# Taking the forget-gate logits in plain float32 on four 32-column tiles, one step behind each x unit

### What is the reference?

```python
h = _rmsnorm(x, norm_g)                      # (1, 512, 2048)
proj = einsum('bsd,dn->bsn', h, w_in)        # w_in: 2048 x (3*1024 + 8 + 3*1024)
q, k, v, f_logit, z_attn, x_lru, z_lru = split(proj, SPLITS)
log_f = log_sigmoid(f_logit + b_f)           # (1, 512, 8)
c = cumsum(log_f)                            # enters the attention logits
...
attn = _rmsnorm(attn, attn_norm_g) * silu(z_attn)
u = _causal_depthwise_conv(x_lru, conv_w, conv_b)
lru = _rmsnorm(_rg_lru(u, ...), lru_norm_g) * silu(z_lru)
y = _rmsnorm(x + concat([attn, lru]) @ w_out, final_norm_g)
```

### What was edited?

`wf_g`, the gate weights times the norm gain, replaces the split weights `wf_hl`. The logits are taken from the unit `x s` as it landed, in plain float32. `f_step(s)` makes four matmuls of 256 columns: two blocks of rows times two halves of the tokens, each on 32 columns of the array of its own and so on 32 partitions of bank 7 of its own. `f_step(0)` and `f_step(1)` stand behind step XA 1, the others behind their own step. The slot of a unit `x s` may be loaded again only once its gate step is done. VectorE scales the four pieces into `f_rows`, and `fold_f` adds the two blocks in the product that turns the logits. The owner's sum moves from bank 7 to bank 5.

```diff
@@ -245,12 +245,12 @@
         ident = own("ident", [P, P])
         ones = own("ones", [P, P])
         pair = own("pair", [P, P])
-        fold_f = own("fold_f", [2 * NH, NH])
+        fold_f = own("fold_f", [P, 2, NH])
         head_of_row = own("head_of_row", [NH, P])
         param = own("param", [P, N_PARAM])
         wf_raw = own("wf_raw", [P, KC, NH])
-        wf_hl = own("wf_hl", [P, KC, 2 * NH], F32R)
-        f_rows = own("f_rows", [2 * NH, S])
+        wf_g = own("wf_g", [P, KC, NH])
+        f_rows = own("f_rows", [P, S // 2])
         neg_c = own("neg_c", [NH, S])
         sp_in, sp_e, sp_s, sp_s2, sp_q, softp = (
             own(name, [P, SP_COLS]) for name in ("sp_in", "sp_e", "sp_s", "sp_s2", "sp_q", "softp"))
...
@@ -382,6 +382,7 @@
                     if UNITS[BEFORE[n]][0] == "x":
 
                         sp.wait_ge(sq_made, 2 * UNITS[BEFORE[n]][1] + 2)
+                        sp.wait_ge(f_stepped, UNITS[BEFORE[n]][1] + 1)
                 elif AT_MID <= SLOT[n] < AT_LATE:
 
                     sp.wait_ge(*used(("XB", 7)))
...
@@ -450,6 +451,17 @@
                     mm = nc.tensor.transpose(bank[:, b, c * P:(c + 1) * P], src[:, c * P:(c + 1) * P], ident[:])
                 mm.then_inc(done, 1)
 
+            def f_step(s):
+
+                n = AT["x", s]
+                for kk in range(2):
+                    for half in range(2):
+                        c = 2 * kk + half
+                        at = kk * S + half * S // 2
+                        mm = nc.tensor.matmul(bank[32 * c:32 * c + NH, 7, 0:S // 2], wf_g[:, 2 * s + kk, :],
+                                              raw(n)[:, at:at + S // 2], start=s == 0, stop=s == 7)
+                mm.then_inc(f_stepped, 1)
+
             def gate(t, which, b):
 
                 g = 2 * t + which
...
@@ -471,23 +483,20 @@
                     pe.wait_ge(consts_made, 1)
                     pe.wait_ge(sq_added, KC)
                     nc.tensor.matmul(bank[:, 6, :], ones[:], sq_sum[:], start=True, stop=True).then_inc(x_summed, 1)
+                if s >= 1:
+                    if s == 1:
+                        pe.wait_ge(wf_ready, 1)
+                        f_step(0)
+                    f_step(s)
                 if s == 5:
 
                     pe.wait_ge(consts_made, 1)
                     pe.wait_ge(own_squared, 1)
-                    nc.tensor.matmul(bank[:, 7, 0:2], pair[:], rstd_own[:].broadcast_to([P, 2]), start=True, stop=True
+                    nc.tensor.matmul(bank[:, 5, 0:2], pair[:], rstd_own[:].broadcast_to([P, 2]), start=True, stop=True
                                      ).then_inc(own_summed, 1)
                 for _, i in OWN_A[s]:
                     own_step("Q", i, 4)
 
-
-            pe.wait_ge(own_var, 1)
-            pe.wait_ge(wf_ready, 1)
-            for k in range(KC):
-                nc.tensor.matmul(bank[0:2 * NH, 7, :], wf_hl[:, k, :], xT_hi[:, k, :], start=k == 0, stop=False)
-                mm = nc.tensor.matmul(bank[0:2 * NH, 7, :], wf_hl[:, k, :], xT_lo[:, k, :], start=False,
-                                      stop=k == KC - 1)
-            mm.then_inc(f_done, 1)
 
             for s in range(8):
                 x_step("XB", s)
...
@@ -499,8 +508,8 @@
                     pe.wait_ge(f_copied, 1)
                     pe.wait_ge(x_var, 1)
                     for t in range(TT):
-                        mm = nc.tensor.matmul(bank[:, 6, t * NH:(t + 1) * NH], f_rows[:, t * P:(t + 1) * P],
-                                              fold_f[:], start=True, stop=True)
+                        mm = nc.tensor.matmul(bank[:, 6, t * NH:(t + 1) * NH], f_rows[:, (t % 2) * P:(t % 2 + 1) * P],
+                                              fold_f[:, t // 2, :], start=True, stop=True)
                     mm.then_inc(f_turned, 1)
                 if s == 4:
...
@@ -736,9 +745,6 @@
 
             def early(n):
 
-                if n == 7:
-                    act.wait_ge(wf_loaded, 16)
-                    activate(wf_hl[:, :, 0:NH], wf_raw[:], ACT.Copy).then_inc(wf_hi_ready, 1)
                 if n == 9:
                     act.dma_start(x_res[:].rearrange("p a c -> p (a c)"), args["x_res"]).then_inc(x_own_loaded, 16)
                 if n == 15:
...
@@ -938,7 +944,7 @@
         def _(pool):
             nc.gpsimd.memset(ident[:], 0.0)
             nc.gpsimd.memset(pair[:], 0.0)
-            nc.gpsimd.memset(fold_f[:], 0.0)
+            nc.gpsimd.memset(f_rows[:], 0.0)
             nc.gpsimd.memset(head_of_row[:], 1.0)
             nc.gpsimd.memset(ones_row[:], 1.0)
             nc.gpsimd.memset(ones[:], 1.0).then_inc(zeroed, 1)
...
@@ -955,16 +961,14 @@
 
             diagonal(ident[:], P, 0)
             diagonal(pair[:], P, 0).then_inc(pool_step, 1)
-            diagonal(fold_f[:], NH, 0).then_inc(pool_step, 1)
 
             nc.gpsimd.affine_select(out=head_of_row[:], in_=head_of_row[:], compare_op=ALU.is_ge, fill=0.0, base=0,
                                     pattern=[[1, P]], channel_multiplier=-RUN).then_inc(pool_step, 1)
-            pool.wait_ge(pool_step, 3)
+            pool.wait_ge(pool_step, 2)
             diagonal(pair[:], P, -OWN).then_inc(pool_step, 1)
-            diagonal(fold_f[:], NH, -NH)
             nc.gpsimd.affine_select(out=head_of_row[:], in_=head_of_row[:], compare_op=ALU.is_ge, fill=0.0,
                                     base=RUN - 1, pattern=[[-1, P]], channel_multiplier=RUN).then_inc(pool_step, 1)
-            pool.wait_ge(pool_step, 5)
+            pool.wait_ge(pool_step, 4)
             diagonal(pair[:], P, OWN).then_inc(consts_made, 1)
 
             for k in range(KC):
...
@@ -1114,13 +1118,14 @@
                     nc.vector.tensor_tensor(own_g[:], raw(n).rearrange("p (k o) -> p k o", k=KC),
                                             param[:, V_G:V_G + KC].unsqueeze(2).broadcast_to([P, KC, OWN]), ALU.mult
                                             ).then_inc(own_gained, 1)
-                if n == 10:
-                    dve.wait_ge(wf_hi_ready, 1)
-                    nc.vector.tensor_tensor(wf_hl[:, :, NH:2 * NH], wf_raw[:], wf_hl[:, :, 0:NH].bitcast(F32),
-                                            ALU.subtract).then_inc(wf_ready, 1)
+                if n == AT["own", 0] + 1:
+                    dve.wait_ge(wf_loaded, 16)
+                    nc.vector.tensor_tensor(wf_g[:], wf_raw[:],
+                                            param[:, V_G:V_G + KC].unsqueeze(2).broadcast_to([P, KC, NH]), ALU.mult
+                                            ).then_inc(wf_ready, 1)
                 if n == 22:
                     dve.wait_ge(own_summed, 1)
-                    nc.vector.tensor_scalar(rstd_own[:], bank[:, 7, 0:1], 1.0 / D, EPS, ALU.mult, ALU.add
+                    nc.vector.tensor_scalar(rstd_own[:], bank[:, 5, 0:1], 1.0 / D, EPS, ALU.mult, ALU.add
                                             ).then_inc(own_var, 1)
                 if n == 24:
                     dve.wait_ge(own_std, 1)
...
@@ -1259,9 +1264,16 @@
                 if (kind, i) == ("Q", 11):
                     convolve((0, 1), (2,))
                 if (kind, i) == ("XB", 0):
-                    dve.wait_ge(f_done, 1)
-                    nc.vector.tensor_tensor(f_rows[:], bank[0:2 * NH, 7, :], rstd_x[0:2 * NH, :], ALU.mult
-                                            ).then_inc(f_copied, 1)
+                    dve.wait_ge(f_stepped, 8)
+                    dve.wait_ge(consts_made, 1)
+                    for half in range(2):
+                        nc.vector.tensor_tensor(fold_f[:, half, :], ident[:, 32 * half:32 * half + NH],
+                                                ident[:, 32 * half + 2 * 32:32 * half + 2 * 32 + NH], ALU.add)
+                    for c in range(4):
+                        rows, tokens = slice(32 * c, 32 * c + NH), slice((c % 2) * S // 2, (c % 2 + 1) * S // 2)
+                        ins = nc.vector.tensor_tensor(f_rows[rows, :], bank[rows, 7, 0:S // 2], rstd_x[rows, tokens],
+                                                      ALU.mult)
+                    ins.then_inc(f_copied, 1)
                     convolve((0, 1), (3,))
                 if (kind, i) == ("gA", 0):
                     convolve((2, 3), (1,))
```

More of the change, by code:

```diff
@@ L285, in hybrid_layer @@
         own_gained, own_summed = sem("own_gained"), sem("own_summed")
-        wf_hi_ready, wf_ready = sem("wf_hi_ready"), sem("wf_ready")
+        wf_ready, f_stepped = sem("wf_ready"), sem("f_stepped")
         own_squared, own_var, own_std, own_rstd = (sem(f"own_{s}") for s in ("squared", "var", "std", "rstd"))
@@ L297, in hybrid_layer @@
         q_copied, q_turned, q_ready = (sem(s) for s in ("q_copied", "q_turned", "q_ready"))
-        f_done, f_copied, f_turned, sp_neg, sp_exp, sp_ready, sp_turned, c_ready, bias_done, bias_copied = (
-            sem(s) for s in ("f_done", "f_copied", "f_turned", "sp_neg", "sp_exp", "sp_ready", "sp_turned",
```

(2 more changed lines are left out.)

### What did one profiled run look like?

One profiled execution on the slowest core, in us unless ns is written; L12 is line 12 of the kernel. 1 busy time (PEld: TensorE's weight loads), 2 busy tenths in 40 slices (PEclk: granted clock), 3 DMA queues, 4 the chain that ended last, 5 costly groups with the idle time before them and its releaser, 6 DMA issues.

```text
span 325.0 us, 4439 instructions; the slowest of 8 cores (322.1 to 325.0 us)
## 1 busy us (share of the span) xinstructions
PE 305.0 (94%) x1764; PEld 211.9 (65%) x1764; DVE 165.8 (51%) x199; ACT 123.4 (38%) x192; POOL 121.6 (37%) x93
## 2 busy tenths in 40 slices
PE   0789999999999989999999999999999999999991
PEld 0565666645667656656778687877744888888331
DVE  0899974657915513794593304249576322120202
ACT  2534422205136178413353445251237633432102
POOL 6799997400624356891035313369000000000010
PEclk9999999999999999999999999999999999999997
DMA  5998668977366644476999656667599999999922
GB/s 127 340 323 307 211 200 277 315 197 259 121 199 246 236 153 110 189 240 189 298 330 365 220 190 198 200 204 244 167 286 280 345 344 321 312 344 338 348 93 65
DMA packets 23540, 79.05 MB, mean 243 GB/s; under 512 B 2784, under 2 KB 2912, under 8 KB 23520
## 3 DMA queue, kind: packets, MB, share of 16 engines
q1 hardware_dynamic: 22768, 77.34, 73.7%
q10 hardware_dynamic: 752, 1.43, 1.8%
HBM read 78.24 MB, written 0.52 MB: 242 GB/s over the span
## 4 chain that ended last, share of the span: by engine, by line
PE 87%; DVE 7%; DMA 2%; ACT 1%; issue 1%; SPq 0%; ACTq 0%
PE bank L411 14%; PE bank L443 13%; PE bank L413 12%; PE bank L412 12%; PE bank L654 9%; PE bank L548 9%; PE bank L643 5%; PE bank L566 3%; PE bank L569 3%; PE bank L568 3%; DMA raw_ring<-in_x 2%; DVE xT_lo L1074 2%; DVE w_hl_ring L1082 1%; PE bank L487 1%; DVE u L1153 1%; PE bank L488 1%
## 5 line engine op out<-in xcount | busy, mean ns | idle before, releaser
L411 PE MATMUL bank<-xT_hi,w_hl_ring 128*128 128x512 f32 x128 | 52.1, 407 | 12.0 <-DVE w_hl_ring L1100 10.4
L412 PE MATMUL bank<-xT_lo,w_hl_ring 128*128 128x512 f32 x128 | 50.7, 396 | 0.0
L413 PE MATMUL bank<-xT_hi,w_hl_ring 128*128 128x512 f32 x128 | 50.4, 394 | 0.0
L990 POOL TENSOR_TENSOR u_hl<-u,u_hl 128x512 fp32r<-128x512 f32 x8 | 16.8, 2094 | 70.4 <-ACT u_hl L700 70.4
L411 PEld LDWEIGHTS bank<-xT_hi,w_hl_ring 128*128 128x128 f32 x128 | 24.4, 191 | 25.5 <-DVE w_hl_ring L1100 10.4
L443 PE MATMUL bank<-raw_ring,own_g 128*64 128x512 f32 x164 | 40.7, 608 | 0.0
L1082 DVE TENSOR_TENSOR w_hl_ring<-raw_ring,w_hl_ring 128x1024 fp32r<-128x1024 f32 x15 | 25.2, 1682 | 22.4 <-ACT w_hl_ring L700 22.4
L1052 POOL TENSOR_TENSOR y<-y,gain_out 128x512 f32<-128x512 f32 x1 | 1.3, 1267 | 83.9 <-ACT junk L700 83.9
L1229 DVE TENSOR_TENSOR qk_lo<-bank,qk_hi 128x512 fp32r<-128x512 f32 x16 | 11.0, 688 | 40.1 <-ACT qk_hi L700 40.1
L413 PEld LDWEIGHTS bank<-xT_hi,w_hl_ring 128*128 128x128 f32 x128 | 24.5, 191 | 5.4
L412 PEld LDWEIGHTS bank<-xT_lo,w_hl_ring 128*128 128x128 f32 x128 | 24.5, 191 | 4.8
(11 more groups left out here) (196 smaller groups left out, 566.9 us busy)
## 6 DMA issues: line engine op xcount, KB each, us to landing
raw_ring<-in_Q SPq DMA_DIRECT2D x16, 512.0 KB, 6.9
raw_ring<-in_ZL SPq DMA_DIRECT2D x16, 512.0 KB, 6.1
raw_ring<-in_KT SPq DMA_DIRECT2D x11, 512.0 KB, 6.0
raw_ring<-in_ZA SPq DMA_DIRECT2D x9, 512.0 KB, 6.9
raw_ring<-in_XB SPq DMA_DIRECT2D x8, 512.0 KB, 5.6
raw_ring<-in_OL SPq DMA_DIRECT2D x8, 512.0 KB, 5.0
raw_ring<-in_OA SPq DMA_DIRECT2D x8, 512.0 KB, 18.7
raw_ring<-in_x SPq DMA_DIRECT2D x7, 512.0 KB, 8.2
```

What stands on the lines that cost most here:

```text
L411: nc.tensor.matmul(dst, a_hi, b_hi, start=start, stop=False)
L412: nc.tensor.matmul(dst, a_hi, b_lo, start=False, stop=False)
L413: return nc.tensor.matmul(dst, a_lo, b_hi, start=False, stop=stop)
```

### How long did it take before?

| What | us |
|---|---|
| Median of three runs | 327.17 |
| The profiled execution | 326.77 |
| Its span, slowest core (core 6) | 325.0 |
| TensorE matmuls busy | 305.0 (94%) |
| VectorE, ScalarE, GpSimd busy | 165.8, 123.4, 121.6 |
| First matmul on a Q unit (Q 0) starts | 24.5 |
| Step XA 2 starts | 26.16 |
| Sum of squares (L473) starts | 67.87 |
| Gate logits (L487, L488), start of the first and of pass B | 71.55 and 78.91 |

### What was expected?

TensorE was taken to bound the kernel. Removal -7.4, lost to the normalisation wait +2.2, gate steps +3.0, gate weights +0.3, late loads +3.0 sum to +1.1 us, so 328.3 us, range 325.4 to 331.3 us.

### Faster or slower?

Run time went up by 3.8%.

The changed kernel takes 3.8% longer: ratio 1.038 to the kernel before, 95% interval 1.035 to 1.041. Four runs gave 338.78 to 340.63 us, against a median of 327.33 us before (six runs). Two more, at 360.4 and 361.1 us, had two cores of one die at a granted clock near 0.90; they and three such runs among the experiments, one each of three kernels, are left out. The loss by that ratio is 12.5 us.

A forecast was written before the change was run, and what follows sets the result against it.

The forecast's parts named there:

- the wait for the late loads: Pass A, step XA 3: Q 1, x 3 and XA 3 leave at 25 us, so TensorE waits 3.0 us.
- the removal of the block: Before pass B: 32 split matmuls for the gate logits leave TensorE, -7.4 us, of which 2.2 us are lost.
- the gate weights on VectorE: Ahead of unit XA 2: the gain on the gate weights moves VectorE by 0.3 us.
- nearly hold: Pass A after XA 3: later steps have two steps of lead; the sum has no term for them.
- the wait for the first normalisation: Start of pass B: a bank must be normalised before overwriting; 2.2 us of the removal are lost.
- pass B could start at 74.3 us: Pass boundary: first normalisation, begun at 73.70 us, takes 0.6 us, so pass B starts then, not at 71.55 us.
- Matmuls of the gate steps: Pass A on TensorE: eight steps of four matmuls, 0.5 us each with issue; six in view cost 3.0 us.
- tiles one after another: Gate steps on TensorE: if the four column tiles do not overlap, the kernel is near 333 us.
- The rival that the prediction named: Pass A, step 3: late loads land quickly enough for no wait, 325.3 us; faster by over 0.3%, chance 0.27.

### Why was the prediction wrong?

It said 328.3 us (325.4 to 331.3 us), slower with a chance of 0.46; the ratio puts the changed kernel at 339.8 us. The direction and the path of the largest term were right. The size was off by 11.5 us, in three terms of the sum: the wait for the late loads (with the clock behind it), the removal of the block, and the gate weights on VectorE.

**Main cause.** The main cause of the 12.5 us is that the slot of each x unit is held until its gate step on TensorE. Loads go out in order, so the slot of x 0, freed at about 25 us and no longer at 12 us, holds back the loads of the units behind it. With this hold alone added to the old kernel it took 336.2 us against 326.9 us, 9.3 us more; with only the slot of x 0 held, 8.4 us more (335.7 against 327.3 us). Everything else in the change, run without the hold, cost 5.0 us (331.9 against 326.9 us), so that the hold costs 7.5 us on top of it.

**Wait for the late loads: forecast 3.0 us, measured 9.3 us.** The prediction named the path: burst of loads at 25 us, x 3 late, TensorE waiting at XA 3. It took one core for all, and with later steps it was content ("nearly hold"). Three things were missing. First, the slowest core decides: four cores waited only about 2.0 us at XA 3, the four that reach their first matmul late 3.9 to 5.0 us. On core 3 of the changed kernel the load of x 3 left at 27.0 us and not at 25 us (1.3 us of it the core's later first matmul), took 6.4 us where 5.4 us was allowed, and x 3 was there at 33.4 us and not at 30.4 us. Second, after its wait of 4.95 us the granted clock was 0.51, and the step took 8.3 us in place of 5.7 us; these 2.7 us are part of the 9.3 us. Third, the held slots of x 1 to x 7 cost 5.0 us when held alone, against almost nothing forecast; with x 0 held as well they add about 1 us (9.3 against 8.4 us), which the intervals do not tell from nothing.

**Clock: forecast 0, measured 2.7 us at one wait.** Behind every wait of 3.3 us and more at XA 3, in the changed kernel and with the hold on all slots or on that of x 0 added to the old one, TensorE ran slowly for some microseconds: XA 3 and its own matmuls took 1.5 to 2.7 us longer. Behind waits of about 2.0 us at the same place it did so on one core of four. The Trainium skill, "TensorE: Matmul & The Clock Gate", section "Part 1: The HAM clock gate", puts it that "the default state is throttled, and activity releases the throttle"; the trace agrees with a granted clock of 0.51 from 40 to 46 us, right behind the idle stretch. A wait here has to be priced with what follows it, here a quarter to four fifths as much again.

**Removal of the block: forecast 5.2 us gained of 7.4 us, measured 0.6 us.** The prediction said that 2.2 us of it would be lost to the wait for the first normalisation. This wait came as forecast (2.4 us). But VectorE's queue goes on, over the convolution and the gate rows, to the split of the weights for the next step XB 1. In the old kernel that split ends 11.6 us after the first normalisation begins, 1.9 us before TensorE wants it, so no more than 1.9 us could be gained there. In the changed kernel the gate rows take 1.3 us more of VectorE, a term that the sum did not have, and the split ends after 12.9 us. TensorE, now early, waited for it too, 2.0 to 3.7 us. With 30 of the 32 matmuls taken out of the old kernel, 6.9 us of TensorE's queue, it gained 0.6 us (0.3 to 1.5 us by the interval). The step that failed is "pass B could start at 74.3 us", taken as if the second step of pass B came with it.

**Gate weights on VectorE: forecast 0.3 us, measured 1.1 to 1.4 us.** These lines are from the timelines of the changed kernel, core 3, and of the kernel before, core 6:

```profile
22.05 1.38 DVE L1123 TENSOR_TENSOR wf_g<-wf_raw,param 128x128 f32<-128x128 f32 x1
```

```profile
29.08 1.38 DVE L1119 TENSOR_TENSOR wf_hl<-wf_raw,wf_hl 128x128 fp32r<-128x128 f32 x1
```

The old kernel's comparable operation took as long, where it was in nobody's way. With the hold taken out of the changed kernel, XA 2 started 17.1 us after the first matmul, where it was 15.7 us before, on the same core. On all cores of the changed kernel GpSimd was in the middle of an operation when this product began, and it took 1.12 to 1.38 us. With the gate steps all in the old place and no hold, one core's GpSimd was idle at that moment, and there it took 0.28 us, which is the forecast. Of these traces that is the only core of the kind.

**Matmuls of the gate steps: nearly right.** Forecast 0.5 us for four matmuls on four column tiles. Two steps took 0.98 us (25.91 to 26.89 us), and each in view delayed the next step by 0.5 to 0.7 us, so about 3.5 us for six against 3.0 us forecast. The Trainium skill, "TensorEngine Tiling (Array Packing)", section "Key Properties", has it that different tiles work in parallel; the trace agrees, as one after another the four would take 1.7 us a step, by half of the 0.86 us of a 512-column float32 matmul on the whole array, and all eight steps in a row took 3.64 us. The 333 us that the prediction gave for tiles one after another do not follow from this: six steps of 1.7 us in place of 3.0 us for all would add 7.3 us to its 328.3 us, or about 6 us if XA 3, then wanted 1.2 us later, waits so much less: 334 to 336 us. Had the loss been here, the kernel with the hold alone would not have lost 9.3 us.

**What the terms make.** Measured against forecast, the hold costs 6.3 us more (9.3 against 3.0 us), the removal gains 4.6 us less (0.6 against 5.2 us), the gate weights cost 1.0 us more and the gate steps 0.5 us: together 12.4 us, where 11.5 us were missing. This is a rough account, as the 1.3 us on the gate rows are not in it and the parts, measured alone, add to more than the whole (9.3 and 5.0 us against 12.5 us together). On core 3, against the old kernel's slowest core: 1.7 us until XA 2 (1.3 us of it a later first matmul), 5.6 us more until XA 3, 3.2 us more in step XA 3 and its own matmuls, 3.4 us more from there to XB 2, and XB 2 and the end are both 13.9 us late. The rival that the prediction named, loads quick enough for a faster kernel, fell with the first wait: no core waited less than 1.9 us at XA 3 in the changed kernel.

### What carries over to other kernels?

When a consumer that runs late starts to read a landing buffer, the price can lie in the lead of the loads more than in its reading: ask when the slot is freed now and then, and which loads stand behind that one in the queue. A block of work that looks removable may be what covers another engine's chain. Follow that chain to the second and third thing that it releases, not only to the first. And count a wait of TensorE of a few microseconds with the slow stretch behind it.

### What did the runs show of the hardware?

In all profiled executions the cores of a pair (0 and 1, 2 and 3, and so on) get under way unevenly: counted from its own first instruction, one has its first matmul at 7.7 to 9.3 us, the other at 9.7 us or later. Before, this shifted the spans and did nothing more: from the first matmul to the end every core took 314.4 to 314.6 us. In the changed kernel the late cores of the pairs were 0, 3, 4 and 7, and these are the four slowest. The view of stretches, both cores of one pair in the changed kernel, core 2 and then core 3:

```profile
24.00:32.00 8.00, 7.01 (x38) 4.68 (x36) 3.98 (x3) 2.34 (x3) 4.00 (x4) 1.00 0.94 368
```

```profile
24.00:32.00 8.00, 8.00 (x47) 5.26 (x46) 3.75 (x3) 0.00 (x0) 2.59 (x2) 1.00 0.38 120
```

After the burst core 2 moved 368 GB/s, while core 3, which sent its loads three microseconds later by its own count, moved 120 GB/s in the same stretch; the other three pairs show 333 to 358 GB/s against 130 to 152 GB/s. x 3 took 4.4 us from its issue on core 2 and 6.4 us on core 3. The Trainium skill, "HBM Reference", section "Specifications (TRN2)", says that the two cores of a pair share the bandwidth of their memory; that fits these numbers, though no run here loaded on one core of a pair alone. A part of core 3's low figure is simply that its queue was empty until 26.7 us. How much of the rest is sharing stays open.
